# Retention of the first of two layers: queries turned before they are decayed, scores over 128 rows, scalings and roots on other engines

## The chip, the cores and the metric

The kernel runs on one core of a Trainium2 chip. The metric is the device time of one execution in microseconds, the median of the runs. Engines are named as in the profile: PE is TensorE, PEld its weight loads, DVE VectorE, ACT ScalarE, POOL GpSimd, SP the queue that issues loads.

## The reference

Two layers over 512 tokens of width 1024, in float32. The first one has four heads of differential attention and four heads of bidirectional retention, the second one a convolution and windowed attention. The change lies in the retention alone:

```
def step(state, qkv):                  # chunks of 128 tokens; once forward, once backward
    inner = einsum('bhqk,bhkv->bhqv', einsum('bhqd,bhkd->bhqk', qc, kc) * dmat, vc)
    cross = einsum('bhqd,bhdv->bhqv', qc * xi[..., None], state)
    new_state = chunk_decay * state + einsum('bhkd,bhkv->bhdv', kc * zeta[..., None], vc)
    return new_state, inner + cross
out = _rms(fwd + bwd)                  # x * rsqrt(mean(x * x) + 1e-6) for each token and head
mixed = concatenate([oa * silu(ga), orr * silu(gr)])
x = x + einsum('bse,ed->bsd', mixed, w_out)
```

Queries and keys of a head have 64 columns, values 128. `xi`, `zeta` and `dmat` are powers of the head's decay, one for each direction.

## The kernel before, in words

The projections dominate. The weights come in pieces of 128x1024. Each piece is loaded by SP, rounded to a high part by GpSimd (`w_hi`, L778), and the rest is taken as a low part by VectorE (`w_lo`, L1247). TensorE then makes three products for each tile (L1886 to L1888): 24 of 512 columns a piece. Pieces are numbered n, four to a unit; unit 3 (`U_RQK`, from piece 12) gives the queries and keys of the retention, unit 4 its values, units 5 and 6 the gates, unit 7 (from piece 28) is the output projection `U_O0`. GpSimd rounds piece n+3 while TensorE is at piece n.

Between the projections lie small steps. After each half of a piece, `steps_after(n, half)` lists them, and each engine does its own part of each step in that order. In the stage at hand the place of a step is the half step g = 2(n-12) + half. All engines walk the same list, and all are in order; a step that waits holds everything behind it on its engine. The steps are:

- S, W, TW, AV (g=0 to 18): the attention's scores, weights, transposed weights and products with the values (L1975), one of 16 block steps a half step.
- AN and ON: sums of squares and one root for all 16 tiles (`rsqrt`, 12 dependent small VectorE instructions, L1224 to L1230), then the attention's outputs scaled by VectorE (L1752).
- RN: keys times their decays (`k_decay`, m=0 and 1) and queries times theirs (`q_decay`, m=2 and 3), on VectorE (L1711).
- RT: four transposes on TensorE into `score[:, m % 2]` (L1996), which ScalarE copies out (L994): m=0, 1 keys, 2 to 5 decayed queries, 6, 7 plain queries. Two RT steps stand in each of g=17 to 20.
- KV (L2007): keys by values, of which VectorE makes the running states. RS (L2016): scores of a head, over the 64 rows that are its half of the partitions; VectorE multiplies them by `dmat` (L1741). RA (L2025, L2026): output of a head, which ScalarE copies to `o_raw` and squares. RA m waits for that copy of the head before (`o_free`).
- RB: sum of squares, root and scaling of a head on VectorE (L1761).
- F (L1900): the scaled output is transposed, and VectorE multiplies it by the gate. FL: its low part. TensorE's F waits for `o_normed`.

Before, KV and RS stand at g=22, 24, 26, 28, RA at 24, 26, 28, 30, RB at 25, 27, 31, 33, and F at 21, 22, 23, 25, 27, 29, 34, 36.

## Time and profile before

| | us |
|---|---|
| median of 3 runs | 815.26 (814.83 to 815.39) |
| span of the profiled execution | 811.6 |
| TensorE busy | 805.4 |
| VectorE busy | 634.0 |
| ScalarE busy | 339.9 |
| GpSimd busy | 187.8 |

The span is the time from the first to the last instruction in the profiled execution; the time of a run is taken from outside and holds what lies around the span. The granted clock of TensorE is full (the digit 9) in all 40 slices. A matmul's row in the profile is longer than the distance to the next one, as matmuls overlap. What one costs is read from the starts.

### The profile page before, as it was taken

What the parts mean: (1) busy time and instruction counts of PE and PEld (TensorE: products, weight loads), DVE (VectorE), ACT (ScalarE), POOL (GpSimd) and SP (SyncE); (2) the same over time, 40 slices, a digit from 0 to 9 for tenths busy, and PEclk for the clock granted to TensorE, in tenths of its full rate; (3) what the DMA queues carried; (4) which work ended last, traced back from release to release, by engine and by line L of the source; (5) the groups of instructions that cost most, each with busy time, mean ns of one, the idle gap of its engine ahead of it and who ended that gap; (6) DMA issues with size and microseconds to landing.
All of it is one profiled execution on the core that took longest, in us unless ns stands there. A gap on an engine that the chain in (4) does not pass through costs nothing.

```text
span 811.6 us, 11794 instructions
## 1 busy us (share of the span) xinstructions
PE 805.4 (99%) x4364; PEld 691.4 (85%) x4364; DVE 634.0 (78%) x1112; ACT 339.9 (42%) x721; POOL 187.8 (23%) x189
## 2 busy tenths in 40 slices
PE   9999999999999999999999999999999999999998
PEld 7788888888888888888888888888889988999986
DVE  5998778768984476885578788978798678599998
ACT  4374465632122254342545544551134222455580
POOL 2222111111121221122324555544260114000000
PEclk9999999999999999999999999999999999999999
DMA  7236644445143322336868677596935634866562
GB/s 241 88 96 233 233 155 156 151 161 182 53 156 114 95 78 78 90 93 130 177 144 163 140 151 161 131 182 135 202 104 183 182 98 135 235 184 183 184 203 78
DMA packets 132862, 120.47 MB, mean 148 GB/s; under 512 B 4749, under 2 KB 100550, under 8 KB 132806
## 3 DMA queue, kind: packets, MB, share of 16 engines
q1 hardware_dynamic: 124326, 102.94, 40.9%
q0 software_dynamic: 8448, 16.78, 12.4%
q8 instruction: 35, 0.57, 0.3%
q14 instruction: 21, 0.17, 0.1%
q10 hardware_dynamic: 32, 0.01, 0.0%
HBM read 117.62 MB, written 35.65 MB: 189 GB/s over the span
## 4 chain that ended last, share of the span: by engine, by line
PE 92%; DVE 5%; issue 1%; ACT 1%; DMA 1%; POOL 0%; DVEq 0%; ACTq 0%
PE proj L1886 23%; PE proj L1888 23%; PE proj L1887 23%; PE bank_t L1900 3%; PE bank_o L1975 2%; DVE x L1592 1%; PE score L1888 1%; PE score L1887 1%; PE score L1886 1%; DVE w_lo L1247 1%; PE score L2050 1%; PE score L1960 1%; PE score L1961 1%; PE score L2049 1%; PE bank_o L2068 1%
## 5 line engine op out<-in xcount | busy, mean ns | idle before, releaser
L1247 DVE TENSOR_TENSOR w_lo<-w_raw,w_hi 128x1024 fp32r<-128x1024 f32 x151 | 192.0, 1274 | 44.3 <-POOL w_hi L778 36.1
L778 POOL TENSOR_SCALAR w_hi<-w_raw 128x1024 fp32r<-128x1024 f32 x101 | 118.6, 1174 | 438.6 <-DMA w_raw<-in_w_in_dram 314.6
L1886 PE MATMUL proj<-xt_hi,w_hi 128*128 128x512 f32 (+1 forms) x448 | 171.2, 382 | 0.0
L1888 PE MATMUL proj<-xt_hi,w_lo 128*128 128x512 f32 (+1 forms) x448 | 168.1, 375 | 0.0
L1887 PE MATMUL proj<-xt_lo,w_hi 128*128 128x512 f32 (+1 forms) x448 | 167.8, 374 | 0.0
L1888 PEld LDWEIGHTS proj<-xt_hi,w_lo 128*128 128x128 f32 x448 | 84.4, 188 | 15.6
L1887 PEld LDWEIGHTS proj<-xt_lo,w_hi 128*128 128x128 f32 x448 | 84.5, 189 | 14.1
L1886 PEld LDWEIGHTS proj<-xt_hi,w_hi 128*128 128x128 f32 x448 | 84.5, 189 | 14.0
L1886 PE MATMUL proj<-w_hi,xt_hi 128*128 128x512 f32 x152 | 60.9, 401 | 0.2 <-ACT prob L1012 0.2
L1888 PE MATMUL proj<-w_hi,xt_lo 128*128 128x512 f32 x152 | 59.5, 391 | 0.0
L1887 PE MATMUL proj<-w_lo,xt_hi 128*128 128x512 f32 x152 | 59.4, 391 | 0.0
L917 ACT ACTIVATE w_hi<-w_raw 128x1024 fp32r<-128x1024 f32 x36 | 36.8, 1049 | 8.8 <-DMA w_raw<-w_sums 4.1
L1886 PE MATMUL proj<-w_hi,yc_hi 128*128 128x512 f32 x96 | 38.9, 405 | 0.0
L1888 PE MATMUL proj<-w_hi,yc_lo 128*128 128x512 f32 x96 | 37.6, 392 | 0.0
L1887 PE MATMUL proj<-w_lo,yc_hi 128*128 128x512 f32 x96 | 37.4, 390 | 0.0
L1137 ACT ACTIVATE prob<-prob,neg_mx 128x512 f32<-128x512 f32 x32 | 22.9, 716 | 29.8 <-DVE neg_mx L1691 29.8
L1179 ACT ACTIVATE prob<-prob,neg_m 128x128 f32<-128x128 f32 x64 | 25.0, 391 | 24.3 <-DVE sink_m L1797 24.3
L1886 PEld LDWEIGHTS proj<-w_hi,xt_hi 128*128 128x128 f32 x152 | 28.6, 188 | 6.9 <-ACT prob L1012 0.6
L1888 PEld LDWEIGHTS proj<-w_hi,xt_lo 128*128 128x128 f32 x152 | 28.5, 188 | 6.1
L1887 PEld LDWEIGHTS proj<-w_lo,xt_hi 128*128 128x128 f32 x152 | 28.6, 188 | 6.0 <-issue 0.2
L1688 DVE CUSTOM_DVE_ANT_0 prob<-score,table 128x512 f32<-128x512 f32 x32 | 20.8, 689 | 15.5 <-PE score L1961 15.4
L789 POOL TENSOR_SCALAR_AFFINE_SELECT yc_hi<-pT 128x512 fp32r<-128x512 f32 x28 | 17.6, 647 | 61.6 <-ACT pT L1197 61.6
(471 smaller groups left out, 1871.2 us busy)
## 6 DMA issues: line engine op xcount, KB each, us to landing
w_raw<-in_w_in_dram SPq DMA_DIRECT2D x79, 512.0 KB, 3.8
w_sums<-in_w_in_dram SPq DMA_DIRECT2D x8, 1024.0 KB, 7.0
w_sums<-w_sums POOLq DMA_DIRECT2D x8, 1024.0 KB, 9.1
w_raw<-w_sums SPq DMA_DIRECT2D x16, 512.0 KB, 3.8
w_raw<-w_sums SPq DMA_DIRECT2D x32, 256.0 KB, 3.3
w_raw<-in_w_out_dram SPq DMA_DIRECT2D x14, 512.0 KB, 3.3
w_raw<-in_w_in_dram SPq DMA_DIRECT2D x26, 256.0 KB, 3.3
w_sums<-in_w_attn_out_dram SPq DMA_DIRECT2D x4, 1024.0 KB, 6.5
```

The costliest lines, as they stand in the source:

```text
L778: pool.tensor_scalar(hi, raw, 1.0, 1.0, ALU.mult, ALU.mult).then_inc(hi_done, 1)
L789: pool.affine_select(out=pT_hi[:, c, :, :], in_=pT[:, 0, :, :], compare_op=op, fill=0.0, base=base, pattern=pattern, channel_multiplier=step)
L917: act.activation(hi, raw, ACT.Copy).then_inc(block_hi_done, 1)
L1137: act.activation(prob[:, m % 2, mp, :], prob[:, m % 2, mp, :], ACT.Exp, bias=neg_mx[:, m % 2, mp:mp + 1], accum_out=den[:, m % 2, mp:mp + ...
L1179: act.activation(prob2[:, m % 2, r, 0:P], prob2[:, m % 2, r, 0:P], ACT.Exp, bias=neg_m2[:, m % 4, r:r + 1], accum_out=den2[:, m % 4, r:r + 1])
L1247: dve.tensor_tensor(lo, raw, hi.bitcast(F32), ALU.subtract).then_inc(w_split, 1)
L1688: dve.tensor_tensor_reduce(prob[:, sl, mp, :], score[:, mp, :], table[:, h % 2, CENTRE - i * P:CENTRE - i * P + S], 1.0, -3e38, ALU.subtra ...
L1886: pe.matmul(out, left[0], right[0], start=first, stop=False)
L1887: pe.matmul(out, left[0], right[1], start=False, stop=False)
L1888: return pe.matmul(out, left[1], right[0], start=False, stop=last)
L1900: last = pe.transpose(dst, src, ident[:])
L1975: last = pe.matmul(bank_o[:, i * P:(i + 1) * P], wT[:, m % 2, c * P:(c + 1) * P], va[:, c, h * P:(h + 1) * P], start=(c == 0), stop=(c == 3))
```

## The change

- RT has four steps: m=0, 1 turn the plain queries, m=2, 3 the keys. They stand two by two at g=17 and 19, the first two ahead of AV. VectorE multiplies the turned queries, out of PSUM, by `decays`, a table that is set up beside `dmat` (eight products of 64x512 on m=0, 1, signal `q_decayed`). RN is left with the keys.
- ScalarE copies each turned pair of keys twice, times a column `half_of` that is 1 on one half of the partitions and 0 on the other, into `rk_own`. RS multiplies over all 128 partitions.
- KV, RS and RA move half a step ahead, F and RB are placed anew.
- The scaling of the normalized outputs (ON and RB) goes from VectorE to ScalarE, four products of 128x128 for each head. The roots of the retention's heads go to GpSimd (`retention_root`, a pow by -0.5 on 128x4), behind the rounding of the piece in the second half of the same n. VectorE gives the mean. The one root for the attention stays on VectorE.

```diff
@@ -155,8 +155,8 @@
 DA_FIRST = 4 * U_RQK
-RET_FIRST = DA_STEPS + 6
-RET_NORMS = (RET_FIRST + 3, RET_FIRST + 5, RET_FIRST + 9, RET_FIRST + 11)
+RET_FIRST = DA_STEPS + 5
+RET_NORMS = (RET_FIRST + 3, RET_FIRST + 5, RET_FIRST + 7, RET_FIRST + 9)
 WIN_FIRST = 4 * U_Z0 + 5
@@ -210,6 +210,8 @@
     g = 2 * (n - DA_FIRST) + half
+    if g in (DA_STEPS + 1, DA_STEPS + 3):
+        out += [("RT", g - DA_STEPS - 1), ("RT", g - DA_STEPS)]
     if 3 <= g < DA_STEPS + 3:
@@ -223,18 +225,13 @@
         out.append(("RN", g - 10))
-    if g == DA_STEPS:
-        out += [("RN", 2), ("RN", 3)]
-    x = 2 * (g - DA_STEPS - 1)
-    if 0 <= x < 8:
-        out += [("RT", x), ("RT", x + 1)]
     h, odd = divmod(g - RET_FIRST, 2)
...
             out.append(("RA", h - 1))
-    finals = {21: 0, 22: 1, 23: 2, 25: 3, 27: 4, 29: 5, 34: 6, 36: 7}
+    finals = {22: 0, 23: 1, 24: 2, 26: 3, 28: 4, 30: 5, 32: 6, 34: 7}
     if g in finals:
...
+        decays = sb("decays", [P, 2, RET_HEADS, P], stack=one)
+        rqT = table[:].rearrange("p a t -> p (a t)")[:, 0:2 * S].rearrange("p (m s) -> p m s", m=2)
...
@@ -776,6 +772,15 @@
                 pool.tensor_scalar(hi, raw, 1.0, 1.0, ALU.mult, ALU.mult).then_inc(hi_done, 1)
+
+            def retention_root(m):
+
+                columns = slice(ST * m, ST * m + ST)
+                if m == 0:
+                    pool.memset(minus_half[:], -0.5).then_inc(pool_chain, 1)
+                    pool.wait_ge(pool_chain, 2)
+                pool.wait_ge(o_mean, m + 1)
+                pool.tensor_tensor(rs_o[:, DA_STEPS + ST * m:DA_STEPS + ST * m + ST], ret_mean[:, columns], minus_half[:], ALU.pow).then_inc(o_root, 1)
 
@@ -843,6 +848,9 @@
                             part_keys(m)
+                    for kind, m in STEPS[(n, 0)]:
+                        if half == 1 and kind == "RB":
+                            retention_root(m)
                 if n == 4 * U_Q20:
@@ -988,10 +996,15 @@
                 act.wait_ge(rt_done, m + 1)
-                if m == 6:
-                    act.wait_ge(av_done, DA_STEPS)
-                dst = rkT[:, m, :] if m < 2 else q_decT[:, m - 2, :] if m < 6 else rqT[:, m - 6, :]
-                act.activation(dst, score[:, m % 2, :], ACT.Copy).then_inc(rt_free, 1)
+                if m == 2:
+                    act.wait_ge(halves_set, 4)
+                if m >= 2:
+
+                    for c in range(2):
+                        last = act.activation(rk_own[:, 2 * (m - 2) + c, :], score[:, m % 2, :], ACT.Copy, scale=half_of[:, c:c + 1])
+                else:
+                    last = act.activation(rqT[:, m, :], score[:, m % 2, :], ACT.Copy)
+                last.then_inc(rt_free, 1)
 
@@ -1155,6 +1168,13 @@
                             square(sq[:], o)
+                        elif kind in ("ON", "RB"):
+                            h = m if kind == "ON" else DA_HEADS + m
+                            act.wait_ge(o_root, 1 if kind == "ON" else m + 2)
+                            for i in range(ST):
+                                o = o_raw[:, h % 4, i, :]
+                                last = act.activation(o, o, ACT.Copy, scale=rs_o[:, ST * h + i:ST * h + i + 1])
+                            last.then_inc(o_normed, 1)
                         elif kind == "F":
@@ -1206,6 +1226,7 @@
                         act.activation(dmat[:], dmat[:], ACT.Exp).then_inc(decay_done, 1)
+                        act.activation(decays[:], decays[:], ACT.Exp).then_inc(decay_done, 1)
 
@@ -1218,16 +1239,19 @@
 
-            def rsqrt(n, width):
+            def rsqrt(n, width, out=None, ready=None):
 
...
                 done(dve.tensor_scalar(y.bitcast(I32), t.bitcast(I32), -1.0, float(RSQRT_SEED), ALU.mult, ALU.add))
-                for _ in range(3):
+                for i in range(3):
                     done(dve.scalar_tensor_tensor(out=t, in0=y, scalar=-0.5, in1=y, op0=ALU.mult, op1=ALU.mult))
                     done(dve.tensor_tensor(t, t, v, ALU.mult))
-                    done(dve.scalar_tensor_tensor(out=y, in0=t, scalar=1.5, in1=y, op0=ALU.add, op1=ALU.mult))
+                    if i == 2 and ready is not None:
+                        dve.scalar_tensor_tensor(out=out, in0=t, scalar=1.5, in1=y, op0=ALU.add, op1=ALU.mult).then_inc(ready, 1)
+                    else:
+                        done(dve.scalar_tensor_tensor(out=y, in0=t, scalar=1.5, in1=y, op0=ALU.add, op1=ALU.mult))
 
@@ -1304,17 +1328,26 @@
                 minus_p = diff[:, CENTRE:CENTRE + 1]
-                for k, (sign, steps) in enumerate(((-1.0, 1.0), (1.0, P), (1.0, P - 1.0), (-1.0, 0.0))):
+                for c in range(2):
+                    here, there = halves(c)
+                    dve.memset(half_of[here, c:c + 1], 1.0).then_inc(halves_set, 1)
+                    dve.memset(half_of[there, c:c + 1], 0.0).then_inc(halves_set, 1)
+                for k, (sign, steps) in enumerate(((1.0, P - 1.0), (-1.0, 0.0))):
                     dve.tensor_scalar(steps_to[:, k:k + 1], minus_p, sign, float(steps), ALU.mult, ALU.add).then_inc(dve_chain, 1)
...
                 dve.wait_ge(dve_chain, chain[0])
-                for k in range(4):
-                    dve.tensor_scalar(ret_c[:, k, :], log_g[:, 4 * (k % 2):4 * (k % 2) + 4], steps_to[:, k:k + 1], None, ALU.mult)
-                dve.tensor_scalar(ret_c[:, 4:6, :], log_g[:].rearrange("p (c h) -> p c h", c=2), float(P), None, ALU.mult).then_inc(decay_arg, 1)
+                for k in range(2):
+                    dve.tensor_scalar(ret_c[:, k, :], log_g[:, 4 * k:4 * k + 4], steps_to[:, k:k + 1], None, ALU.mult)
+                last_row = RET_HEADS - 1
+                done(dve.tensor_scalar(decays[:, 0, last_row, :], diff[:, CENTRE:CENTRE + P], minus_p, 1.0, ALU.subtract, ALU.add))
+                done(dve.tensor_scalar(decays[:, 1, last_row, :], decays[:, 0, last_row, :], -1.0, P + 1.0, ALU.mult, ALU.add))
+                dve.tensor_scalar(ret_c[:, 2:4, :], log_g[:].rearrange("p (c h) -> p c h", c=2), float(P), None, ALU.mult).then_inc(decay_arg, 1)
 
...
                 near = diff[:, CENTRE:CENTRE + P]
+                for c in range(2):
+                    dve.tensor_scalar(decays[:, c, h, :], decays[:, c, RET_HEADS - 1, :], log_g[:, 4 * c + h:4 * c + h + 1], None, ALU.mult)
                 done(dve.tensor_scalar(dmat[:, h, :], near, neg_log_b[:, h:h + 1], None, ALU.mult))
@@ -1706,11 +1739,21 @@
                                 wait_evacuated(dve, U_RQK, j)
-                        c = m % 2
-                        src = rqk[:, :, 256:512] if m < 2 else rqk[:, :, 0:256]
-                        dve.tensor_tensor((k_decay if m < 2 else q_decay)[:, :, :, c, :], src.rearrange("p s (h d) -> p s h d", h=RET_HEADS),
-                                          ret_c[:, 2 + c if m < 2 else c, :].unsqueeze(1).unsqueeze(3).broadcast_to([P, ST, RET_HEADS, HD]),
+                        dve.tensor_tensor(k_decay[:, :, :, m, :], rqk[:, :, 256:512].rearrange("p s (h d) -> p s h d", h=RET_HEADS),
+                                          ret_c[:, m, :].unsqueeze(1).unsqueeze(3).broadcast_to([P, ST, RET_HEADS, HD]),
                                           ALU.mult).then_inc(ret_scaled, 1)
+                    elif kind == "RT" and m < 2:
+
+                        if m == 0:
+                            dve.wait_ge(decay_done, 3)
+                        dve.wait_ge(rt_free, m + 1)
+                        for c in range(2):
+                            here, h = slice(c * HD, (c + 1) * HD), 2 * m + c
+                            for d in range(2):
+                                last = dve.tensor_tensor(q_decT[d * HD:(d + 1) * HD, h, :].rearrange("p (s q) -> p s q", s=ST),
+                                                         score[here, m % 2, :].rearrange("p (s q) -> p s q", s=ST),
+                                                         decays[here, d, h, :].unsqueeze(1).broadcast_to([HD, ST, P]), ALU.mult)
+                        last.then_inc(q_decayed, 1)
                     elif kind == "KV":
...
@@ -1746,19 +1789,13 @@
                             dve.wait_ge(sq_used, sums[0])
-                            rsqrt(DA_STEPS, P)
-                    elif kind == "ON":
-                        o = o_raw[:, m, :, :]
-                        dve.tensor_tensor(o, o, rs_y[:, ST * m:ST * m + ST].unsqueeze(2).broadcast_to([P, ST, P]), ALU.mult).then_inc(o_normed, 1)
+                            rsqrt(DA_STEPS, P, rs_o[:, 0:DA_STEPS], o_root)
                     elif kind == "RB":
 
-                        h = m
-                        head_sums(rs_v[:, 0:ST], sq[:], ST)
+                        mean = ret_mean[:, ST * m:ST * m + ST]
+                        head_sums(mean, sq[:], ST)
                         dve.wait_ge(sq_used, sums[0])
-                        dve.wait_ge(o_normed, DA_HEADS + h)
-                        rsqrt(ST, P)
-                        o = o_raw[:, h, :, :]
-                        dve.tensor_tensor(o, o, rs_y[:, 0:ST].unsqueeze(2).broadcast_to([P, ST, P]), ALU.mult).then_inc(o_normed, 1)
+                        dve.tensor_scalar(mean, mean, 1.0 / P, EPS, ALU.mult, ALU.add).then_inc(o_mean, 1)
                     elif kind == "F":
@@ -1981,24 +2018,19 @@
                         pe.wait_ge(rt_free, m - 1)
+                        pe.wait_ge(q_decayed, m - 1)
                     if m == 0:
...
                             wait_evacuated(pe, U_RQK, j)
-                    if m == 2:
-                        pe.wait_ge(ret_scaled, 4)
                     for s in range(ST):
-                        if m < 2:
-                            src = rqk[:, s, 256 + m * P:256 + (m + 1) * P]
-                        elif m < 6:
-                            src = q_decay[:, s, m - 2, :, :].rearrange("p c d -> p (c d)")
-                        else:
-                            src = rqk[:, s, (m - 6) * P:(m - 5) * P]
+                        src = rqk[:, s, m * P:(m + 1) * P] if m < 2 else rqk[:, s, 256 + (m - 2) * P:256 + (m - 1) * P]
                         last = pe.transpose(score[:, m % 2, s * P:(s + 1) * P], src, ident[:])
...
                     if m == 0:
-                        pe.wait_ge(rt_free, 8)
+                        pe.wait_ge(rt_free, 4)
+                        pe.wait_ge(ret_scaled, 2)
                         for j in range(ST):
@@ -2011,10 +2043,9 @@
                         pe.wait_ge(kr_free, 2 * m)
-                    r = slice((m % 2) * HD, (m % 2 + 1) * HD)
                     for c in range(ST):
-                        last = pe.matmul(score[:, 1, c * P:(c + 1) * P], rkT[r, m // 2, c * P:(c + 1) * P],
-                                         rqT[r, m // 2, c * P:(c + 1) * P], start=True, stop=True)
+                        last = pe.matmul(score[:, 1, c * P:(c + 1) * P], rk_own[:, m, c * P:(c + 1) * P],
+                                         rqT[:, m // 2, c * P:(c + 1) * P], start=True, stop=True)
                     last.then_inc(kr_done, 1)
...
 

```

## Rows read from the trace of the kernel before

**Rows 1.** The page: busy time, share of the span and instructions of each engine.

```profile
PE 805.4 (99%) x4364; PEld 691.4 (85%) x4364; DVE 634.0 (78%) x1112; ACT 339.9 (42%) x721; POOL 187.8 (23%) x189
```

**Rows 2.** Waits of TensorE in the whole span: us in total, times, longest.

```profile
core 0 of [0], span 811.6 us
PE proj L2075 <- DVE sq L1249: 1.5, 1, 1.5
...
PE bank_t L1900 <- DVE q_stack L1665: 0.2, 1, 0.2
```

**Rows 3.** Timeline of TensorE around transposes: start us, us, line, out<-in, shape, count.

```profile
164.78 1.05 PE L1975 MATMUL bank_o<-va,wT 128*128 128x128 f32 x8
...
169.75 1.05 PE L1975 MATMUL bank_o<-va,wT 128*128 128x128 f32 x8
170.64 1.04 PE L1996 MATMUL score<-ident,q_decay 128*128 128x128 f32 x8
...
174.26 1.04 PE L1996 MATMUL score<-ident,q_decay 128*128 128x128 f32 x8
...
175.36 0.39 PE L1887 MATMUL proj<-xt_lo,w_hi 128*128 128x512 f32 x1
```

**Rows 4.** Timeline of TensorE around the 64-row scores, heads 0 and 1.

```profile
184.71 1.05 PE L2007 MATMUL score<-vr,k_decay 128*128 128x128 f32 x8
185.69 1.16 PE L2016 MATMUL score<-rqT,rkT 64*128 64x128 f32 x8
186.78 0.66 PE L1900 MATMUL bank_t<-ident,o_raw 128*128 128x128 f32 x4
...
195.28 0.49 PE L2025 MATMUL bank_o<-vr,prob 128*128 128x128 f32 x2
195.61 0.39 PE L2026 MATMUL bank_o<-prob,q_decT 128*128 128x128 f32 x2
195.83 0.39 PE L2025 MATMUL bank_o<-vr,prob 128*128 128x128 f32 x2
```

**Rows 5.** Busy time of each engine in a stretch of 20 us.

```profile
200.00:220.00 20.00, 20.00 (x124) 17.43 (x123) 18.58 (x53) 4.88 (x8) 2.15 (x2) 1.00 0.16 54
```

**Rows 6.** Timeline of VectorE before the first root; in brackets idle time before.

```profile
163.07 2.36 DVE L1711 TENSOR_TENSOR q_decay<-rqk,ret_c 128x1024 f32<-128x1024 f32 x2
...
174.09 0.69 DVE L1328 TENSOR_REDUCE rs_v<-sq 128x4 f32<-128x512 f32 x1 [5.02 <-ACT sq L898]
```

**Rows 7.** Single lines of code: count, ns min/median/max, first and last start, shapes.

```profile
L1741 DVE TENSOR_TENSOR prob<-score,dmat x4: 691/692/693, 188.4 to 220.1; 128x512 f32<-128x512 f32 x4
L1665 DVE SCALAR_TENSOR_TENSOR q_stack<-bank_t,q2ws,q_stack x8: 744/750/756, 337.7 to 348.9; 64x512 fp32r<-64x512 f32 x8
L994 ACT ACTIVATE q_decT<-score x4: 593/595/599, 171.3 to 175.4; 128x512 f32<-128x512 f32 x4
L1185 ACT ACTIVATE prob<-prob,rec x64: 384/388/407, 388.7 to 543.3; 128x128 f32<-128x128 f32 x64
L1761 DVE TENSOR_TENSOR o_raw<-o_raw,rs_y x4: 691/692/694, 205.2 to 238.3; 128x512 f32<-128x512 f32 x4
```

**Rows 8.** VectorE where the decays are set up, timeline and one line of code.

```profile
92.57 0.69 DVE L1688 CUSTOM_DVE_ANT_0 prob<-score,table 128x512 f32<-128x512 f32 x1
...
112.58 0.69 DVE L1688 CUSTOM_DVE_ANT_0 prob<-score,table 128x512 f32<-128x512 f32 x1 [1.20 <-PE score L1961]
...
L1318 DVE TENSOR_SCALAR dmat<-diff,neg_log_b x4: 278/279/283, 100.7 to 131.0; 128x128 f32<-128x128 f32 x4
```

**Rows 9.** Timeline of TensorE and VectorE from F of head 3 to RA 2.

```profile
199.91 0.60 PE L1900 MATMUL bank_t<-ident,o_raw 128*128 128x128 f32 x4
...
202.09 0.17 DVE L1224 TENSOR_SCALAR rs_v<-rs_v 128x4 f32<-128x4 f32 x1
...
215.08 0.49 PE L2025 MATMUL bank_o<-vr,prob 128*128 128x128 f32 x2
```

**Rows 10.** GpSimd: one line of code, a select over 512 elements.

```profile
L789 POOL TENSOR_SCALAR_AFFINE_SELECT yc_hi<-pT x28: 627/635/1001, 395.1 to 550.8; 128x512 fp32r<-128x512 f32 x28
```

More of the change, by code:

```diff
@@ L346, in build @@
         scoring.close()
-        q_decay = sb("q_decay", [P, ST, RET_HEADS, 2, HD], stack=one)
+        rk_own = sb("rk_own", [P, RET_HEADS, S], stack=one)
         q_decT = sb("q_decT", [P, RET_HEADS, S], stack=one)
@@ L354, in build @@
         prob = sb("prob", [P, 2, 2, S], stack=one)
[L355 to L358 removed]
+        wT = sb("wT", [P, 2, S], stack=one)
         sq = sb("sq", [P, S], stack=one)
```

20 lines of the change are left out of this document (8 added, 12 removed).

## The prediction

> **What bounds the kernel now.** I read the page's first section first: TensorE is busy 99% of the 811.6 us span, VectorE 78%, ScalarE 42% [rows 1]. The waits of TensorE come next. Over the whole span they are four, from 1.5 us down to 0.2 us, and 2.4 us in all [rows 2]; the longest is the one before the first warm-up product, far ahead of the stage that is changed. So the reader is to see that in this stage nothing but TensorE's own queue decides: an edit pays by what it takes out of that queue, and costs by any new wait that it puts into it. Busy time alone doesn't show what an instruction costs, since each row's duration overlaps the next one. I therefore use starts in TensorE's timeline, from one row to the next. The stretches of 20 us show the other two engines in this stage: from 200 to 220 VectorE is busy 18.6 us and ScalarE 4.9 us [rows 5]. Work that goes from the first to the second goes where there is room.
>
> The sum is made against the profiled execution's span of 811.6 us. The median of the timed runs is 815.26 us, 3.7 us more, which is what lies around the span; I take that part as unchanged.
>
> **Transposes (RT), on the path.** Before, eight RT steps of four transposes turn the keys (2), the decayed queries (4) and the plain queries (2). After, four steps are left: two for the queries, two for the keys. Steps come in pairs. One pair starts at 174.26 and the second product after it at 175.36, 1.10 us later. Two products without a pair between them start 0.23 us apart, so a pair costs 1.10 - 0.23 = 0.87 us [rows 3]. Two pairs go: 2 x 0.87 = **-1.74 us**. The two that stay move (to the head of half step g=17, and to g=19), at the same price.
>
> **Scores of retention (RS), on the path.** Before, RS multiplies 64 rows, with the head picked by the half of the partitions. After, it takes all 128 rows, and `rk_own` holds zeros in the other head's half. The number of matmuls and their columns stay. In the rows, eight matmuls of 128 rows (AV) take 0.89 us up to the next step [rows 3]. The KV step, also 128 rows, takes 0.98 up to RS, which is 0.09 more. RS with 64 rows takes 1.09 up to the next step, which is 0.20 more. And the first pair of RA matmuls after RS takes 0.33 where the next pair takes 0.22, 0.11 more [rows 4]. Together 0.40 us for each head are spent on going to 64 rows and back; in head 0 the last of the three is about half as large. I take 4 x 0.40 less 0.05 = **-1.55 us**. The bounds are zero (the gaps have another cause and stay) and -1.6 us. Inside RS the matmuls themselves cost the same either way: RS less its gaps is the 0.89 us of AV. I take the upper end because the first RS has no wait of its own in the code and shows the gap as the others do.
>
> Two rules of the Trainium skill pull apart here. "TensorE: Matmul & The Clock Gate", section Step-by-step, says that the time goes by columns and that the number of rows doesn't matter; by that the padding brings nothing and the sum would be -1.74 + 0.1. "TensorEngine Tiling (Array Packing)", section Key Properties, says that a change of tiling mode drains TensorE; by that the gaps go, as I sum it. The gap of 0.09, 0.20 and 0.11 us around each 64-row block agrees with the second, and no row yet shows RS with 128 rows.
>
> **Setting up the decays, beside the path.** At g=2 `prepare_decays` loses two small column operations and two of the `ret_c` products, and gains four memsets and two 128x128 operations, each of which is waited for. The nearest row for these is 0.28 us [rows 8]. That is some 0.5 us more. There VectorE has no idle time in front of the score reading at 92.57 [rows 8], so the reading comes up to 0.5 us late and the transposition of the weights behind it with it. I price it at +0.1 us, between 0 and +0.3, as only one half step is concerned. In the four `prepare_matrix` calls two more operations of 0.28 us each lie in front of a score reading that has 1.2 us of idle time before it [rows 8]: nothing. The Exp over `decays` is one more ScalarE instruction at g=12, over 1024 elements, on an engine with room.
>
> **Decaying the queries on VectorE, beside the path.** At g=16 two products of 2.36 us together go (`q_decay`) [rows 6]. At g=17 and after come eight products of 64x512 out of PSUM. Bounds for one are 0.69 us (128x512 from PSUM by a broadcast matrix) and 0.75 (64x512 from PSUM, two inputs) [rows 7]; 5.5 to 6.0 us in all. Their cover: VectorE idles 5.0 us before 174.09 [rows 6]. The new wait is TensorE's on `q_decayed` at g=19, and behind it are all further products. TensorE turns the first queries from 164.78 on [rows 3]. With 0.6 us for the turn and 0.6 for ScalarE's copy [rows 7], VectorE starts near 166.0 and ends by 172.0. TensorE comes to g=19 at 174.26 - 0.87 = 173.4, so 1.4 us are left. Each of the eight could take 0.92 us before TensorE waits.
>
> ScalarE then makes four copies for the keys where it made two, 0.60 us each [rows 7], from 174 to 176.6. KV 0 needs them. It stood at 184.71 [rows 4] and comes one half step earlier (twelve products of 0.23 us and an F step of 0.4, 3.2 us) and 1.7 us sooner: 179.8, so 3 us are left. **0**, with +0.5 as the bad end.
>
> **Scalings on ScalarE, beside the path.** VectorE loses eight normalizing products of 0.69 us [rows 7] and, for the four retention heads, the eleven instructions behind the first one of each root, some 2.9 us each time (from 202.09 + 0.2 to the product at 205.2) [rows 7, 9]. ScalarE gains 32 products of 128x128. The nearest row is 0.39 us for one [rows 7], at most 1.6 us for a head (less where they overlap, which I put at 1.2) and 10 to 13 us in all, into an engine that is idle for 15 us of 20 [rows 5]. The skill's "ScalarE: Activation LUTs", section Rules for kernel authors, would leave a product on VectorE. For one head the rows agree, 0.69 against up to 1.6; but neither engine's time is on the path here, and by either the sum is the same.
>
> **Roots on GpSimd.** They stand behind the rounding of piece n+3. GpSimd is busy 23% of the span [rows 1], and the roots are wanted by F two pieces later. Queued behind the pow on GpSimd is only the next rounding, for a piece that TensorE reaches three pieces later. No row shows a pow. The nearest is a 128x512 select at 0.64 us [rows 10]; 128x4 elements may take less, or several us. I take 1 us, covered: **0**.
>
> **Order.** KV and RS move half a step ahead, F and RB are set anew. VectorE has 8 x 0.69 + 4 x 2.9, some 17 us, less to do from g=19 to g=30, so its answers come no later. The number of matmuls is the same, and the rest of the kernel follows TensorE and shifts as a block.
>
> Sum: -1.74 - 1.55 + 0.1 = -3.2 us. 811.6 - 3.2 = 808.4 us of span, and 815.26 - 3.2 = **812.1 us**.
>
> **Rival 1, the padding saves nothing.** The gaps around RS belong to something else, or come back elsewhere. Then -1.74 + 0.1: 813.6 us. For it: no row with 128 rows in RS. Against it: the gap stands at all four heads and at none of the 128-row neighbours. Chance 0.13.
>
> **Rival 2, a new wait gives back part.** VectorE is late at `q_decayed`, or the decay set-up delays the score pipeline, or a half step has too little cover in the new order: 1 to 3 us come back, 813.1 to 815.1 us. For it: 1.4 us of room at g=19 and none at g=2. Against it: after g=19 VectorE's load falls. Chance 0.14.
>
> **Rival 3, slower: the root holds ScalarE.** ScalarE works in order. From g=24 it stands at the RB step until the root is there, and behind it are a tanh and the copy of RA 1, for which RA 2 on TensorE waits (`o_free`). From F to that RA are 215.08 - 199.91 = 15.2 us, less 0.8 for two heads' gaps: 14.4. The mean is ready 2.4 us after F (202.09 + 0.2) [rows 9]. Scalings, tanh and copy take some 2.4 us more. 9.6 us are left for a pow, and each us beyond falls on TensorE at RA 2 and again at RA 3. It turns slower past some 11 us; at 20 us it costs 2 x 10.4, so 833 us. The skill's "GPSIMD Engine Reference", section Instruction dispatch, adds about 6 us to the first call of freshly loaded code; by that, an estimate of some 7 us for the first root, it would still be covered. Chance 0.06.
>
> **Rival 4, more than forecast.** Small late answers of VectorE in the old order go as well: 811.5 us. Chance 0.05.
>
> **How the numbers follow.** The forecast has 0.62. A measurement of this kernel can tell about 0.2%, 1.6 us, from no change, so the bound is 813.6. Faster: 0.62 + 0.05, half of rival 1 (it lies on the bound) and a fifth of rival 2: 0.76. Slower: rival 3 and a little of rival 2: 0.08. Same: 0.16. The range takes in the forecast with its bounds, rival 1 and most of rival 2: 811.3 to 814.6.
>
> **What would show it.** In the profile after: 16 instead of 32 transposes at the RT line; KV and RS at 0.89 us each and the first RA pair at 0.22; no wait of TensorE on VectorE at g=19 nor on ScalarE at RA 2; ScalarE near 8 us of each 20; the pow well under 9 us. It is wrong if RS keeps 1.09 us, if waits of TensorE appear from 164 to 245 us, or if the savings in this stage are paid back later.

## The result and the profile after

The kernel after takes 811.22 us (median of 4 runs, 810.49 to 811.76), the kernel before 815.05 us beside it (4 runs, 814.55 to 815.39). The ratio is 0.9949, with a 95% interval of 0.9935 to 0.9964: 3.8 us less, where 3.2 were forecast. The same kernel in a later comparison gave 811.28 against 814.77 us, ratio 0.9958 (0.9945 to 0.9971), 3.5 us less. The profiled execution of after took 811.28 us, 809.4 of them in the span. Of the hundred or so runs of the kernel before in all comparisons here, seven took 822 to 826 us at a mean granted clock of 0.993 to 0.996; they pull on the ratios more than on the medians, and no profile shows one.

The waits of TensorE over the whole span of the kernel after (us in total, times, longest) answer to [rows 2]:

```profile
core 0 of [0], span 809.4 us
PE proj L2106 <- DVE sq L1273: 1.5, 1, 1.5
PE bank_t L1937 <- DVE yc_hi L1698: 0.5, 1, 0.5
PE bank_t L1937 <- DVE q_stack L1698: 0.3, 1, 0.3
PE proj L1923 <- ACT prob L1025: 0.2, 1, 0.2
```

None of them lies in the changed stage: the 1.5 us is the one of before, ahead of the first warm-up product, the 0.2 us (at 58.7 us) stood there before too, and the L1698 rows belong to layer 2. TensorE is still what bounds the stage. Its timeline there (start, duration, line, out<-in, shape, count) shows both savings; the blocks answer to [rows 3, 4]:

```profile
173.98 1.03 PE L2027 MATMUL score<-ident,rqk 128*128 128x128 f32 x8
174.77 0.48 PE L1923 MATMUL proj<-xt_hi,w_hi 128*128 128x512 f32 x1
...
188.03 1.05 PE L2039 MATMUL score<-vr,k_decay 128*128 128x128 f32 x8
188.92 1.06 PE L2047 MATMUL score<-table,rk_own 128*128 128x128 f32 x8
189.81 0.39 PE L2056 MATMUL bank_o<-vr,prob 128*128 128x128 f32 x2
190.04 0.39 PE L2057 MATMUL bank_o<-prob,q_decT 128*128 128x128 f32 x2
```

From start to start, KV takes 0.89 us up to RS (0.98 before), RS 0.89 up to RA (1.09), and the first RA pair 0.23 (0.33). Of the two pairs of RT steps that are left, one takes 0.87 up to AV (165.38 to 166.25); the other takes 0.79 up to the first product, as the pair at 174.26 did before (0.79, to 175.05).

The side engines: VectorE's eight decaying products, ScalarE's scalings of one head behind the root, and two of GpSimd's four pow (in brackets idle time before, and what ended it):

```profile
166.71 5.62 DVE L1753 TENSOR_TENSOR q_decT<-score,decays 64x512 f32<-64x512 f32 x8 [0.44 <-ACT table L1006]
...
199.66 1.28 ACT L1176 ACTIVATE o_raw<-o_raw,rs_o 128x128 f32<-128x128 f32 x4 [2.79 <-POOL rs_o L783]
...
197.75 1.88 POOL L783 TENSOR_TENSOR rs_o<-ret_mean,minus_half 128x4 f32<-128x4 f32 x1 [4.23 <-DVE ret_mean L1798]
206.58 1.93 POOL L783 TENSOR_TENSOR rs_o<-ret_mean,minus_half 128x4 f32<-128x4 f32 x1 [3.89 <-DVE ret_mean L1798]
```

The stretch that answers to [rows 5] (us, then busy time of PE, PEld, DVE, ACT, POOL, the granted clock, DMA share, GB/s):

```profile
200.00:220.00 20.00, 20.00 (x126) 17.71 (x125) 16.10 (x31) 9.00 (x22) 6.36 (x4) 1.00 0.21 72
```

VectorE falls from 18.6 to 16.1 us of 20, ScalarE rises from 4.9 to 9.0, GpSimd from 2.2 to 6.4, and TensorE stays full at a clock of 1.00.

**Place by place.** Both kernels issue the same 3456 matmuls of projections. The start of the k-th of them in one profile less its start in the first profile of before tells where time goes. The table has the change of that offset over each stretch, in us, for four profiles of each kernel (times by before's first profile; layer 1's retention lies between 153 and 256):

| profile | to 153 us | 153 to 256 | 256 to 371 | from 371 | sum | span |
|---|---|---|---|---|---|---|
| before, first | 0 | 0 | 0 | 0 | 0 | 811.6 |
| before, second | +0.25 | +0.44 | +0.41 | -0.02 | +1.1 | 812.7 |
| before, third | +0.43 | -0.10 | -0.17 | +0.81 | +1.0 | 812.5 |
| before, fourth | +0.49 | -0.16 | -0.35 | +0.65 | +0.6 | 812.2 |
| after, first | +0.60 | -3.33 | +0.61 | 0.00 | -2.1 | 809.4 |
| after, second | +1.16 | -3.02 | +0.42 | -0.01 | -1.5 | 810.1 |
| after, third | +1.17 | -3.41 | +0.03 | -0.05 | -2.3 | 809.3 |
| after, fourth | +0.12 | -3.45 | +0.14 | -0.03 | -3.2 | 808.4 |

In the changed stretch the means are +0.05 and -3.30, so the stage itself gives 3.35 us. What differs outside it differs about as much between two profiles of one kernel. In the two first profiles the offset also shows where a pair of RT steps is gone: it falls by 0.87 us at 171.4 and by 0.89 at 178.7 to 179.0.

### The profile page after: what moved, and what is told of

It is laid out like the page before. It is cut to its first block, busy times and chain, and to the rows that moved or that the text cites. A ratio compares the mean times of both kernels' runs of the same rounds, so it can differ in the third digit from the quotient of the medians.

```text
span 809.4 us, 11761 instructions
## 1 busy us (share of the span) xinstructions
PE 803.0 (99%) x4348; PEld 689.7 (85%) x4348; DVE 627.0 (77%) x1076; ACT 349.6 (43%) x752; POOL 193.4 (24%) x194
## 4 chain that ended last, share of the span: by engine, by line
PE 88%; DVE 8%; issue 1%; ACT 1%; DMA 1%; POOL 0%; DVEq 0%; ACTq 0%
PE proj L1923 22%; PE proj L1925 22%; PE proj L1924 22%; PE bank_t L1937 3%; DVE w_lo L1271 2%; PE bank_o L2012 2%; DVE x L1625 1%; PE score L1925 1%; PE score L1924 1%; PE score L1923 1%; PE score L2081 1%; PE score L2080 1%; PE score L1998 1%; PE score L1997 1%; PE bank_o L2099 1%
## 5 line engine op out<-in xcount | busy, mean ns | idle before, releaser
L774 POOL TENSOR_SCALAR w_hi<-w_raw 128x1024 fp32r<-128x1024 f32 x101 | 116.7, 1156 | 417.7 <-DMA w_raw<-in_w_in_dram 318.7
L1721 DVE CUSTOM_DVE_ANT_0 prob<-score,table 128x512 f32<-128x512 f32 x32 | 20.8, 688 | 13.2 <-PE score L1998 13.2
```

Source lines behind the costliest of these rows:

```text
L774: pool.tensor_scalar(hi, raw, 1.0, 1.0, ALU.mult, ALU.mult).then_inc(hi_done, 1)
L1721: dve.tensor_tensor_reduce(prob[:, sl, mp, :], score[:, mp, :], table[:, h % 2, CENTRE - i * P:CENTRE - i * P + S], 1.0, -3e38, ALU.subtra ...
```

## The experiments

**b_again, a_again, and four more profiles.** First the plain question: the medians differed by 3.8 us, the first two spans by 2.2. Both kernels were profiled again, unchanged.

> The kernel before, unchanged, profiled and timed again. The timed medians differ by 3.8 us, the two profiled spans by 2.2 us only. Theory 'lucky profile': the profiled execution of before was one of its shorter ones, and time less span is 1.9 us for both kernels, as in the runs of the kernel after; then this span reads 812.6 to 813.5 us and the first product or the loads near 335 to 370 us come later than in the first profile. Rival 'the ends': before really spends 3.7 us outside its span; then the span is 811.6 within 0.3 us again. Ratio 1.000 in both.

Measured: 815.14 us against 814.77, ratio 1.0021 (0.9994 to 1.0047; by the medians alone 1.0005), and this span:

```profile
core 0: 812.7 us, clock 1.000
```

In each run of these two kernels the time is 1.8 to 2.1 us above the span. So the 3.7 us that the forecast put around the span were not there: the profiled execution of before, 811.6 us of span, took some 813.5 us and was one of the shorter ones (most runs of before lie from 813.2 to 816.6 us), while 815.26 is the median of others.

> The kernel after, unchanged, again. All theories: ratio 0.995 (0.9943 to 0.9958). It tells what moves between two profiles of one kernel: if the +0.5 us near 367 us (a late load in layer 2) is chance, it is absent here or elsewhere, and the span is 808.5 to 809.5; if it belongs to the change, it stands at the same place with the same size.

Measured: ratio 0.9958, span 810.1. The 0.5 us at L1698 was there again, but the sums outside the stage were others; hence four more.

> The kernel before once more, for a third profile. Open: the medians differ by 3.5 to 3.8 us, the offset of the first product kept through the changed stage (148 to 228 us) gives 3.1 to 3.3. Theory 'chance delays': outside that stage before loses 0.3 to 1.7 us against its first profile at scattered places (the start, 244 to 260, 290, 340 to 380, 500, 650 us), at other places in each execution. Rival 'a place of its own': it loses at the same place each time, and the kernel after does not.

> The kernel before, a fourth profile. Both theories as for the third: delays of 0.3 to 1.7 us at scattered places, or at the same place each time.

> The kernel after, a third profile. Stage 148 to 228 us: TensorE's steps there take the same time as in the first two, within 0.1 us, so 3.1 to 3.3 us less than before. Outside it: theory 'chance delays': -0.9 to +0.5 us against its first profile, at scattered places.

> The kernel after, a fourth profile. The stage as in the third; outside it -0.9 to +0.5 us against the first profile, at scattered places, if the delays fall by chance.

Measured: 814.53, 814.20, 811.33 and 810.30 us; the table above. Delays of 0.2 to 0.9 us stand in both kernels, at changing places: the start, near 40, 250, 300, 500 and between 650 and 770 us. One wait outside the stage is in all four profiles of before and in none of after, 0.45 us for `xt_hi` near 6 us. It isn't time that the change saves: behind it before stands at offsets of -0.16 to +0.52 us, after at +0.15 to +0.33, and on_dve, old_order and others with the change have the wait too. So the rival has no place to name. One place goes the other way: in three of the four profiles of after TensorE waits 0.4 or 0.5 us for L1698 near 367 us, in layer 2, and in none of before; in the first of them VectorE had stood idle 0.5 us there for a late rounding of weights. Over all profiles of this document this wait stands in 7 of 12 whose queries are decayed on VectorE and in none of the 6 others, which speaks against pure chance. So the change may give back some 0.3 us later, and why is not settled. Four against four, the spans average 812.25 and 809.3 us: 2.95 us, the 3.35 of the stage less 0.4 outside it. The medians' 3.5 and 3.8 are above that; so few runs don't tell whether chance delays make the rest, and nothing here attributes it further.

**rs64: the padding undone.**

```diff
+r = slice((m % 2) * HD, (m % 2 + 1) * HD)
 for c in range(ST):
-    last = pe.matmul(score[:, 1, ...], rk_own[:, m, ...], rqT[:, m // 2, ...], start=True, stop=True)
+    last = pe.matmul(score[:, 1, ...], rk_own[r, m, ...], rqT[r, m // 2, ...], start=True, stop=True)
```

> The kernel after, but RS multiplies the 64 rows of its own head, as before (rk_own and its zeros are still written; the result is the same). Theory 'switch': the gaps of 0.09, 0.20 and 0.11 us around each RS come back, +1.55 us against the kernel after (808.4 would be 810.0 of span), ratio to before 0.9972; RS to the next step 1.09 instead of 0.89, the first RA pair 0.33 instead of 0.22. Rival 'padding saves nothing': within 0.2 us of the kernel after, ratio 0.995.

Measured: 812.64 us, ratio 0.9975 (0.9965 to 0.9986), 1.4 us above after. TensorE's timeline around RS of head 1:

```profile
188.61 1.05 PE L2039 MATMUL score<-vr,k_decay 128*128 128x128 f32 x8
189.59 1.16 PE L2048 MATMUL score<-table,rk_own 64*128 64x128 f32 x8
190.68 0.49 PE L2057 MATMUL bank_o<-vr,prob 128*128 128x128 f32 x2
191.00 0.39 PE L2058 MATMUL bank_o<-prob,q_decT 128*128 128x128 f32 x2
```

Starts 0.98, 1.09 and 0.32 apart, where after has 0.89, 0.89 and 0.23. The offset to after grows by 0.39 us at each of heads 1 to 3, and by 1.56 us from 167 to 212 us. The gaps are those of [rows 4], and they come with the 64 rows.

**alternate: what is paid, the rows or the change of rows?**

```diff
 for c in range(ST):
+    r = slice((m % 2) * HD, (m % 2 + 1) * HD) if c % 2 == 0 else slice(0, P)
-    last = pe.matmul(score[:, 1, ...], rk_own[:, m, ...], rqT[:, m // 2, ...], start=True, stop=True)
+    last = pe.matmul(score[:, 1, ...], rk_own[r, m, ...], rqT[r, m // 2, ...], start=True, stop=True)
```

> The kernel after, with every second one of the four RS matmuls of a head at 64 rows (c = 0 and 2) and the others at 128 (same result). In rs64 each head cost 0.39 us more, for four matmuls of 64 rows in one block. Theory 'switch' (time is paid where the number of rows changes): two blocks of 64 rows for each head, so twice as much, 0.7 to 0.8 us for each head and some +3.1 us against the kernel after, ratio to before 0.9995. Rival 'a 64-row matmul is itself slower': half as many as in rs64, so half as much, +0.2 us for each head and +0.8 in all, ratio 0.9968.

Measured: 813.86 us, ratio 0.9976 (0.9951 to 1.0000), 2.6 us above after. Head 1, the RS block and what follows:

```profile
189.65 1.74 PE L2048 MATMUL score<-table,rk_own 64*128 64x128 f32 x8
191.22 0.39 PE L2057 MATMUL bank_o<-vr,prob 128*128 128x128 f32 x2
```

RS takes 1.57 us up to RA, 0.68 more than after, and KV before it again 0.98 (+0.09): 0.77 us for each head, with half as many 64-row matmuls as rs64. In the stage that is 3.0 us. Two visits to 64 rows cost twice one visit. The price is on the change, and the rival's 0.2 us for each head falls.

**pad128: the padding alone, in the kernel before.**

```diff
-dst = rkT[:, m, :] if m < 2 else ...
+for c in range(2):                     # m < 2: two copies, the other head's half zero
+    last = act.activation(rk_own[2 * m + c], score[:, m % 2, :], ACT.Copy, scale=half_of[:, c:c + 1])
...
-pe.matmul(score[:, 1, ...], rkT[r, m // 2, ...], rqT[r, m // 2, ...], ...)
+pe.matmul(score[:, 1, ...], rk_own[m][:, ...], rqT[:, m // 2, ...], ...)
```

> The kernel before with one part of the change alone: RS multiplies 128 rows, with keys whose other half is zero (ScalarE writes them with four scaled copies instead of two; the 8 RT steps, the order and VectorE's root and scalings stay). Theory 'switch': -1.55 us, ratio 0.9981. Rival 'padding saves nothing': ratio 1.000. If the two parts are independent, this and rs64 add up to the whole: -1.55 and -1.74, rest of the -3.8 us in neither.

Measured: 814.55 us, ratio 0.9987 (0.9967 to 1.0008): by time not to be told from either. In the trace the offset to before falls by 0.40, 0.40 and 0.37 us over heads 1 to 3, as it should, but it had risen by 0.58 near 170 us. A wait of TensorE and two rows of ScalarE tell why:

```profile
PE bank_o L1989 <- ACT wT L1142: 0.3, 1, 0.3
...
168.39 1.27 ACT L999 ACTIVATE rkT<-score,half_of 128x512 f32<-128x512 f32 x2
...
170.05 0.61 ACT L1142 ACTIVATE wT<-bank_t 128x512 f32<-128x512 f32 x1
```

In the order of before the keys are turned first, and their copies stand ahead of the copy of the last weights `wT` in ScalarE's queue. With four of them instead of two it starts at 170.05 (168.23 before), and AV waits for it. The change turns the queries first.

**on_dve: normalizing given back to VectorE.**

```diff
-pool.tensor_tensor(rs_o[...], ret_mean[:, columns], minus_half[:], ALU.pow).then_inc(o_root, 1)
...
-last = act.activation(o, o, ACT.Copy, scale=rs_o[:, ST * h + i:ST * h + i + 1])
...
+rsqrt(ST, P, root, o_root)
+dve.tensor_tensor(o, o, root.unsqueeze(2).broadcast_to([P, ST, P]), ALU.mult).then_inc(o_normed, 1)
```

> The kernel after with normalizing given back to VectorE: the root of each retention head by the eleven-instruction loop of before, and the eight scalings as one broadcast product each; ScalarE and GpSimd lose theirs. The order of the steps stays that of after. Prediction's claim: neither engine's time is on the path, so 0 (within 0.2 us) against the kernel after, ratio 0.9955. Rival 'small late answers': VectorE has some 17 us more to do from 184 to 234 us and TensorE waits for it at RA or F: +0.5 to +2 us, with waits of TensorE on kr_free or F's gT/o_raw in that stretch.

Measured: 818.98 us, ratio 1.0037 (1.0014 to 1.0059): 7.7 us above after, and slower than before. This was priced at 0. The waits, VectorE's load in the middle of the stage, and TensorE's timeline at the wait:

```profile
PE proj L1922 <- DVE gT L1397: 5.3, 1, 5.3
...
205.00:225.00 20.00, 20.00 (x118) 17.42 (x117) 18.73 (x50) 4.39 (x8) 2.67 (x2) 1.00 0.17 54
...
226.11 0.39 PE L1924 MATMUL proj<-w_hi,mix_lo 128*128 128x512 f32 x1
231.79 0.80 PE L1922 MATMUL proj<-w_hi,mix_hi 128*128 128x512 f32 x1 [5.29 <-DVE gT L1397]
```

From 205 to 231 us VectorE has no gap longer than 0.15 us. The root and scaling of a head stand in its queue ahead of the evacuation of `gT` (L1397), which slips further with each head, until TensorE has no bank left. The wait is 5.3 us of the 8.0 us by which the offset grows; the other 2.7 are the clock (last section).

**old_order: the same with before's order.**

```diff
-RET_FIRST = DA_STEPS + 5
-RET_NORMS = (RET_FIRST + 3, RET_FIRST + 5, RET_FIRST + 7, RET_FIRST + 9)
+RET_FIRST = DA_STEPS + 6
+RET_NORMS = (RET_FIRST + 3, RET_FIRST + 5, RET_FIRST + 9, RET_FIRST + 11)
...
-    finals = {22: 0, 23: 1, 24: 2, 26: 3, 28: 4, 30: 5, 32: 6, 34: 7}
+    finals = {21: 0, 22: 1, 23: 2, 25: 3, 27: 4, 29: 5, 34: 6, 36: 7}
```

> on_dve (normalizing and roots on VectorE) with the order of before as well: KV 0 half a step later, RB and F at the half steps of before; of the change only the earlier queries, the four RT steps and the 128-row RS are left. on_dve cost 7.7 us because VectorE had no idle time from 205 to 231 us and TensorE waited 5.3 us for the evacuation of gT. Theory 'the scalings only buy the new order': with the old order VectorE keeps up as before, so ratio 0.996 and the time of after within 0.3 us: all of the gain is RT and RS. Rival 'the moved work itself pays': +1 us or more against after, with waits of TensorE on VectorE between 184 and 245 us.

Measured: 813.00 us, ratio 0.9972 (0.9961 to 0.9984), 1.7 us above after; in the stage 2.2 us (-1.08 from 153 to 256, where after has -3.30). VectorE's load and TensorE's wait:

```profile
180.00:200.00 20.00, 18.45 (x114) 16.05 (x113) 19.41 (x35) 4.35 (x7) 2.09 (x2) 1.00 0.48 159
...
189.70 0.52 PE L1933 MATMUL bank_t<-ident,o_raw 128*128 128x128 f32 x3 [1.55 <-DVE gT L1798]
```

VectorE is busy 19.4 of 20 us. TensorE comes sooner to KV 0 and the first F, since two RT pairs are gone, but VectorE does not, as it has the eight decaying products on top. F 1 waits for the product of F 0. The rival was right: the moved work pays once TensorE's queue is shorter. (The kernel after with the order of before, the fourth corner of this square, was not run.)

**scale_only: scalings and roots moved, in the kernel before.**

```diff
-rsqrt(ST, P)
-dve.tensor_tensor(o, o, rs_y[:, 0:ST].unsqueeze(2).broadcast_to([P, ST, P]), ALU.mult).then_inc(o_normed, 1)
...
+pool.tensor_tensor(rs_o[...], ret_mean[:, columns], minus_half[:], ALU.pow).then_inc(o_root, 1)
...
+last = act.activation(o, o, ACT.Copy, scale=rs_o[:, ST * h + i:ST * h + i + 1])
```

> The kernel before with the other part of the change alone: the eight scalings on ScalarE and the four roots by pow on GpSimd; the eight RT steps, the 64-row RS and the order of before stay. Before, TensorE had no wait for VectorE from 170 to 245 us. Theory 'cover': work off the path is worth nothing where nothing waits for it, so ratio 1.000 (0.998 to 1.002) and the offset to before stays within 0.2 us from 170 to 245 us; only once RT and RS shorten TensorE's queue by 3.1 us is it worth the 1.3 to 1.9 us that old_order lost. Rival 'small late answers': it is worth 1 us or more already here, 0.9985 or less.

Measured: 815.46 us against 814.50, ratio 1.0004 (0.9981 to 1.0028); the offset to before jumps by 1.03 us between 189 and 191 us. ScalarE, VectorE and TensorE there:

```profile
183.04 2.44 ACT L1175 ACTIVATE o_raw<-o_raw,rs_o 128x128 f32<-128x128 f32 x8
185.38 0.62 ACT L1039 ACTIVATE th<-gT 128x512 f32<-128x512 f32 x1
...
186.04 1.10 DVE L1699 SCALAR_TENSOR_TENSOR gT<-th,gT 128x512 f32<-128x512 f32 x1 [2.88 <-ACT th L1039]
...
191.12 0.63 PE L1916 MATMUL bank_t<-ident,o_raw 128*128 128x128 f32 x4 [0.84 <-DVE gT L1781]
```

The scalings of heads 2 and 3 stand ahead of a tanh in ScalarE's queue. It starts at 185.38 (184.22 before), VectorE stands idle 2.9 us for it, and F 1 on TensorE waits 0.8 us. So the cost was not 0, but +1.0 us in this trace; the times alone can't tell it from none.

**decay_twice: the room at `q_decayed`.**

```diff
 for d in range(2):
+    dve.tensor_tensor(rk_own[d * HD:(d + 1) * HD, h, :]..., score[here, m % 2, :]..., decays[here, d, h, :]..., ALU.mult)
     last = dve.tensor_tensor(q_decT[d * HD:(d + 1) * HD, h, :]..., ...)
```

> The kernel after with each of the eight decaying products issued twice (the first into rk_own, which is overwritten later; same result): 5.6 us more on VectorE. After, they ended at 172.33 and TensorE came to RT 2 at 173.98, 1.65 us of room (forecast 1.4). Theory: TensorE waits 5.6 - 1.65 = 4.0 us at RT 2 and nothing takes it back: +4.0 us, ratio 1.0005. Rival: the first two products alone decide at RT 2 (it needs only the first pair's products) and the rest is hidden: under +1.5 us.

Measured: 813.73 us, ratio 0.9978 (0.9953 to 1.0002), 2.45 us above after; +3.0 in the stage. TensorE at the two RT steps for the keys:

```profile
173.70 0.60 PE L2030 MATMUL score<-ident,rqk 128*128 128x128 f32 x4
177.01 0.63 PE L2030 MATMUL score<-ident,rqk 128*128 128x128 f32 x4 [2.71 <-DVE q_decT L1756]
```

Neither number was met. RT 2 goes through, for it needs only the products of the first pair of heads; RT 3 waits for the rest. After, they ended at 172.33 and RT 3 came at 174.42: 2.1 us of room. The sixteen ended at 176.86 after 10.4 us, 4.8 more than the eight; 4.8 less 2.1 is 2.7, and so is the wait. Nothing takes it back.

**pow4 and pow8: the room for the root.**

```diff
 pool.wait_ge(o_mean, m + 1)
+for r in range(N - 1):
+    pool.tensor_tensor(pow_again[:, r, :], ret_mean[:, columns], minus_half[:], ALU.pow)
```

> The kernel after with each root's pow issued four times on GpSimd (three results unused): 4 x 1.9 = 7.6 us for each root. By the prediction (9.6 us of room for one pow): 0. Rival 'chain of heads': ScalarE copies RA m+1 out only behind the scaling of head m, and the next mean needs that copy, so one head takes pow + 4.5 us (scaling 1.3, tanh 0.6, copy 0.6, square 0.6, sums and mean some 1.4) and that repeats: 12.1 us where the means stand 8.7 us apart; the fourth root is then ready at about 241 us and TensorE waits for it at the last F (233.4): +6 to +9 us.

Measured: 811.56 us, ratio 0.9947 (0.9920 to 0.9973), as after. But four pow took 4.9 to 5.3 us, not 7.6, since one right behind another takes 1.0 us, so this told the two apart less than it should. Twice as many:

> The kernel after with each root's pow issued eight times (seven results unused). In pow4 four took 4.9 to 5.3 us, so a further one takes 1.0 us, and eight take 8.9 to 9.3 us. By the prediction (9.6 us of room for one pow, each us beyond paid at RA 2 and RA 3): 0. Rival 'chain of heads' with pow4's numbers: mean m+1 stands behind copy and square of the next RA, which stand behind the scaling of head m: 8.9 + 4.1 = 13.0 us from one mean to the next, where they lie 9 us apart; the fourth root is ready at 197.8 + 4 x 8.9 + 3 x 4.1 = 245.7 and its scaling at 246.9, where the last F stands at 233.4: +13 us, ratio 1.011.

Measured: 826.68 us, ratio 1.0143 (1.0129 to 1.0157), 15.4 us above after. GpSimd and the two longest waits of TensorE:

```profile
197.41 8.16 POOL L784 TENSOR_TENSOR pow_again<-ret_mean,minus_half 128x4 f32<-128x4 f32 x7 [4.15 <-DVE ret_mean L1800]
...
210.65 8.24 POOL L784 TENSOR_TENSOR pow_again<-ret_mean,minus_half 128x4 f32<-128x4 f32 x7 [3.07 <-DVE ret_mean L1800]
...
223.90 7.98 POOL L784 TENSOR_TENSOR pow_again<-ret_mean,minus_half 128x4 f32<-128x4 f32 x7 [3.01 <-DVE ret_mean L1800]
...
PE bank_o L2058 <- ACT o_raw L1170: 5.4, 1, 5.4
PE proj L1925 <- DVE gT L1408: 3.8, 1, 3.8
```

The pow begin 13.0 to 13.2 us apart, as the chain says (9.1 for eight pow + 4.1), and the fourth root was there at 245.9 (245.7 expected), its scaling at 247.2. The last F started 2.0 us later still, at 249.2. ScalarE, VectorE and TensorE there:

```profile
247.08 0.62 ACT L1042 ACTIVATE th<-gT 128x512 f32<-128x512 f32 x1
...
247.73 0.69 DVE L1712 SCALAR_TENSOR_TENSOR gT<-th,gT 128x512 f32<-128x512 f32 x1 [8.59 <-ACT th L1042]
248.34 0.68 DVE L1804 SCALAR_TENSOR_TENSOR gT<-bank_t,gT 128x512 f32<-128x512 f32 x1
...
249.17 0.63 PE L1939 MATMUL bank_t<-ident,o_raw 128*128 128x128 f32 x4 [0.93 <-DVE gT L1804]
```

Behind the scaling stands a tanh on ScalarE; VectorE, in order, waits for it before it comes to the product of F 6, and F 7 on TensorE waits for that product. These three steps are the part of the 15.4 us that the chain didn't have. TensorE's granted clock was also low after its waits (0.57 from 220 to 228 us, 0.61 from 236 to 244), but by 248.1 it had done its products and stood idle, so at the last F the root's chain decides and not the clock.

**setup_later: the set-up of the decays out of g=2.**

```diff
 def prepare_matrix(h):
+    if h == 0:      # the two 128x128 operations over decays, from prepare_decays
+    if h == 1:      # the four memsets of half_of, from prepare_decays
```

> The kernel after with the set-up of the decays taken out of g=2: the two 128x128 operations go ahead of the first prepare_matrix (g=4), the four memsets ahead of the second. There VectorE has 1.2 us of idle time in front of a score reading. Prediction priced the set-up at g=2 with +0.1 us (0 to +0.3): then this is 0.1 us faster than after in the offset between g=2 and g=6, and not to be told from it in time (ratio 0.995 to 0.996). Rival 'it costs 0.3 or nothing'.

Measured: 810.97 us, ratio 0.9950 (0.9938 to 0.9963), 0.3 below after and not to be told from it. VectorE's third score reading of that stage, in the kernel after (93.49) and in setup_later (92.45):

```profile
93.49 0.69 DVE L1721 CUSTOM_DVE_ANT_0 prob<-score,table 128x512 f32<-128x512 f32 x1
...
92.45 0.69 DVE L1724 CUSTOM_DVE_ANT_0 prob<-score,table 128x512 f32<-128x512 f32 x1 [1.08 <-PE score L2001]
```

Against the offset of -0.49 us between the two kernels at that place, the reading is 0.55 us sooner. TensorE's offset moves by 0.03 us. VectorE was late as forecast, and TensorE hardly noticed.

## Why the prediction was right, and where it was not

**The bound and the direction: right.** TensorE's own queue decided, and the two cuts in it came through.

**RS: right.** Forecast -1.55 us, measured 1.56 by undoing it (rs64), with the three gaps at the places named. alternate showed the cause: what is paid is the change of rows, once for each visit, 0.39 us for a visit to 64 rows and back. Of the two pages weighed, the Trainium skill's "TensorEngine Tiling (Array Packing)", section Key Properties, says that a change of tiling mode drains TensorE; the trace agrees with it in place and in kind, and that the time is a drain no run here can show. The Trainium skill's "TensorE: Matmul & The Clock Gate", section Step-by-step, by which the number of rows doesn't matter, holds here among blocks of one number of rows: RS with 128 rows takes 0.89 us, as AV does.

**RT: right.** Forecast -1.74. No run undid it, but the offset falls by 0.87 and 0.89 us, 1.76 together, at the two places where a pair is gone. The stage gave 3.35 us, and less RS 1.56 that leaves 1.8 for RT and all that lies beside it.

**Decay set-up: right in kind.** +0.5 us on VectorE as forecast (0.55); +0.1 on the path was too much, 0.03 was measured. With -0.07 this is a mis-sized term of the sum, and a small one.

**Decaying on VectorE: right.** The eight took 5.62 us (5.5 to 6.0), ending at 172.33 (172.0). The room was 2.1 us instead of 1.4, because the step named, RT 2 (it came at 173.98, not 173.4), wants only half of them.

**Scalings and order at 0: right in the sum, wrong as a reason.** "Neither engine's time is on the path" was read from the trace of before, in which TensorE's queue still had the 3.3 us that the change removes. Moved alone in the old order they cost 1.0 us (scale_only). Not moved they cost 1.7 us with the old order and 7.7 us with the new one. The edit is free only together with the others, and their saving comes whole only with it. The prediction had the number for it: VectorE, busy 18.6 of 20 us [rows 5], has 1.4 us to spare in that stretch, and is the next bound once 3.3 us are taken out of TensorE's queue.

**Roots at 0: right, the price and the room wrong.** pow took 1.9 us where 1 was taken, and was covered. The room of 9.6 us was worked out for one head only. ScalarE works in order, so the mean of the next head waits for the scaling of this one; a head takes pow + 4.1 us, and the means lie 7.7 to 9.5 us apart (8.7 on average), so the room is some 5 us. With 9.1 us for a root, still inside the forecast's 9.6, the kernel was 15.4 us slower. Rival 3 was the right mechanism: the wait on ScalarE, with RA 2 waiting for `o_free` (5.4 us in pow8) and the room put nearly twice too high. The Trainium skill's "GPSIMD Engine Reference", section Instruction dispatch, would add about 6 us to a first call of fresh code. The first pow here began 0.15 us behind its mean and took 1.88 us, the later ones 1.92, so no run here shows that.

**The rivals.** Rival 1 (padding saves nothing) fell to rs64, rival 2 (a new wait) to the list of waits. Rival 4 (late answers go as well) has no place in the stage: 3.35 us were measured where the two path terms gave 3.29.

**The time.** 812.1 us were forecast, 811.22 measured, just below the range that began at 811.3. The terms for the path were not what failed: -3.29 us for RT and RS against 3.35 in the stage, and +0.1 against 0.03. What failed is the last step, "815.26 - 3.2", and the low end of the range. That step takes the median of three runs as exact. The kernel before took 815.05 us beside the kernel after, which gives 811.9 where 811.22 was measured, and 814.77 us later, which gives 811.6 where 811.28 was measured. The 0.3 to 0.6 us that remain lie outside the terms; which delays make them stays open. The prediction had a sign of this in hand: the span was 3.7 us short of the median. It put that down to "what lies around the span", which is 1.9 us; the other 1.8 were the spread of single executions. And the low end had no room for that spread: the bounds of the costs end at 811.9 (-1.74 - 1.6), rival 4 lies at 811.5, and 811.3 leaves 0.2 us beyond it, where the runs of after alone lie between 810.3 and 812.0 us. That a sum of the right size landed outside is therefore partly bad luck, of less than 0.1 us, and partly a range drawn too tight.

## What to carry to other kernels

An edit beside the path is free only against the queue as it will be, not as it is: after a saving of x us on the bounding engine, look at every engine with less than x us of idle time in that stretch, and ask what stands ahead of its next answer. Where an engine works in order through several heads, work out the room for one step over the whole loop (step plus what must follow it before the next one can start), not from one gap. Keep matmuls beside each other at one number of rows: zeros in the unused half cost nothing on TensorE (0.89 us as for AV), but something must write them, and in pad128 the two more copies on ScalarE cost TensorE 0.58 us, as they stood ahead of a copy that it waits for. And put the spread of single runs into the range before any mechanism.

## What the runs showed of the hardware

**A short pow costs less in a row.** One pow over 128x4 elements on GpSimd takes 1.9 us by itself and 1.0 us behind another one (8.16 us for seven).

**A wait can cost more than its length.** TensorE's granted clock behind the 5.3 us wait of on_dve:

```profile
226.00:231.00 5.00, 0.50 (x3) 0.07 (x1) 4.55 (x15) 0.21 (x1) 1.04 (x1) 0.92 0.51 193
231.00:236.00 5.00, 4.21 (x12) 3.43 (x13) 3.70 (x6) 1.26 (x2) 0.00 (x0) 0.50 0.00 0
236.00:241.00 5.00, 5.00 (x21) 3.99 (x21) 0.75 (x2) 0.00 (x0) 0.00 (x0) 0.90 0.31 91
```

It had been idle for 5.3 us, then ran at 0.50 of full speed, the lower of its two levels (1.2 of 2.4 GHz), from 231 to 236 us, which cost 2.7 us more. In pow8 too the clock was low after waits, 0.57 from 220 to 228 us after one of 5.4 us, and 0.61 from 236 to 244 after one of 3.8. After the 2.7 us wait of decay_twice it stayed at 1.00:

```profile
177.00:181.00 4.00, 3.99 (x20) 3.39 (x21) 3.62 (x13) 1.27 (x2) 1.06 (x1) 1.00 0.73 260
```

**Single executions spread more than the terms of the sum.** The four profiles of after, which are of one and the same kernel, differ by 1.05 us in the first 153 us alone. The delays of 0.2 to 0.9 us stand at changing places.
